# Expert stages in slabs of 512 columns with a ninth tile run in line, and TensorE passes ordered high half first

## The diff under test

E2 gets a stage of its own kind (Wide). An expert's width of 2816 is taken as five slabs of 512 and a last one of 256, gate and up each a group of four blocks of 128 by 1024 in a bank of its own, down a group of four (two for the last slab); the blocks of all tiles share six buffers in one sequence. The stage is written out without a loop. It runs nine tiles: the eight experts and, as the ninth, the first overflow tile, whose expert is read from the routed list; further overflow tiles still go to the dynamic loop. The scattered results of all nine tiles stay in four PSUM banks, and x is scaled and added once behind them, in place of one addition per expert and half. The list of overflow tiles is made inside the first step and no more ahead of it. In E0, E1 and E2 TensorE takes a block's passes with the high half first and waits for the low half only in front of its passes. The number of matmuls of 512 columns in one tile of E2 stays at 396.

```diff
-    caps, maxx, experts, units, lg_bank = (HALF, HALF + P), 7, 16, 2, 4
+    caps, maxx, experts, units, lg_bank, done = (HALF, HALF + P), 7, 16, 2, 4, 0
+    def __init__(self, tag, wg, wu, wd, layer):
+        self.tag, self.wg, self.wu, self.wd, self.layer = tag, wg, wu, wd, layer
+class Wide:
+    caps, maxx, experts, runs, units, slabs, lg_bank, done = (P,), 3, 8, 9, 11, 6, 4, 1
     def __init__(self, tag, wg, wu, wd, layer):
...
+    def steps_of(ph):
+        return [(e, n) for e in range(ph.runs) for n in range(ph.slabs)]
+    def full(ph, n):
+        return n < ph.slabs - 1
+    def unit_of(ph, e, n):
+        return ph.g0 + ph.units * e + 2 * n
+    def units_done(ph, e, n):
+        return unit_of(ph, e, n) + (2 if full(ph, n) else 1)
+    def slab_blocks(ph, e, n, part):
+        if part == 1 and not full(ph, n):
+            return []
+        count = (4 if full(ph, n) else 2) if part == 2 else 4
+        return [(e, n, part, kg) for kg in range(count)]
...
+        p.sequence = []
+        for i, (e, n) in enumerate(steps):
+            p.sequence += slab_blocks(ph, e, n, 0) + slab_blocks(ph, e, n, 1)
+            if i:
+                p.sequence += slab_blocks(ph, *steps[i - 1], 2)
+        p.sequence += slab_blocks(ph, *steps[-1], 2)
+        p.position = {b: k for k, b in enumerate(p.sequence)}
...
+    def wide_buffer(ph, block):
+        return plan[ph.tag].position[block] % 6
+    def wide_buffer_user(ph, block):
+        p = plan[ph.tag]
+        k = p.position[block] - 6
+        return p.sequence[k] if k >= 0 else None
     gu_fills, dn_fills = [0] * RING, [0] * RING
...
+    def load_wide(sp, ph):
+        p = plan[ph.tag]
+        def gate_up(w, e, n):
+            for part in range(2 if full(ph, n) else 1):
+                q, fill = p.gu_slot[e, n, part]
+                old = p.gu_at.get((q, fill - 1))
+                for half in range(2):
+                    k = slice(4 * half, 4 * half + 4)
+                    if old:
+                        sp.wait_ge(*wide_low(ph, *old, 2 * half + 1))
+                    elif half == 0 and p.prev_gu[q] is not None:
+                        wait(sp, *p.prev_gu[q])
+                    if full(ph, n):
+                        sp.dma_start(B.gu[q][:, k, :], w[part][:, k, 512 * n:512 * n + 512]).then_inc(s.gu_in[q], 16)
+                if not full(ph, n):
+                    for m in range(2):
+                        sp.dma_start(B.gu[q][:, :, FC * m:FC * m + FC],
+                                     w[m][:, :, 512 * n:512 * n + FC]).then_inc(s.gu_in[q], 16)
+        def down(w, e, n):
+            for half in range(2 if full(ph, n) else 1):
+                q, fill = p.dn_slot[e, n, half]
+                old = p.dn_at.get((q, fill - 1))
+                if old:
+                    sp.wait_ge(*wide_low(ph, old[0], old[1], 2, 2 * old[2] + 1))
+                elif p.prev_dn[q] is not None:
+                    wait(sp, *p.prev_dn[q])
+                r = 4 * n + 2 * half
+                sp.dma_start(B.dn[q][:], w[2][:, r:r + 2, :]).then_inc(s.dn_in[q], 16)
+        before_ = None
+        for e in range(ph.runs):
+            if e < ph.experts:
+                which = e
+            else:
+                sp.wait_ge(sem("routed"), ph.r + 1)
+                which = sp.value_load(B.xi[0:1, 0:1], min_val=0, max_val=ph.experts - 1)
+            w = [m[ph.layer, which] for m in (ph.wg, ph.wu, ph.wd)]
+            for n in range(ph.slabs):
+                gate_up(w, e, n)
+                if before_:
...
+    def pe_wide_gate_or_up(pe, ph, e, n, part):
+        for block in slab_blocks(ph, e, n, part):
+            b, kg = wide_buffer(ph, block), block[3]
+            pe.wait_ge(*wide_high(ph, *block))
+            for k in (2 * kg, 2 * kg + 1):
+                for m, x in enumerate((B.xehi, B.xelo)):
+                    pe.matmul(PS[:, part, :], x[e % 2][:, k, :],
+                              B.whi[:, b, (k % 2) * 512:(k % 2 + 1) * 512],
+                              start=(k == 0 and m == 0), stop=False, skip_group_check=True)
+            pe.wait_ge(*wide_low(ph, *block))
+            for k in (2 * kg, 2 * kg + 1):
+                mm = pe.matmul(PS[:, part, :], B.xehi[e % 2][:, k, :],
+                               B.wlo[:, b, (k % 2) * 512:(k % 2 + 1) * 512],
+                               start=False, stop=(k == KD - 1), skip_group_check=True)
+            mm.then_inc(s.gu_used, 1)
+    def pe_wide_turn(pe, ph, e, n):
+        pe.wait_ge(s.h_done, units_done(ph, e, n))
+        chunks = 4 if full(ph, n) else 2
+        for c in range(chunks):
+            mm = pe.transpose(PS[:, 1, c * P:(c + 1) * P], h_wide[:, c * P:(c + 1) * P], ident)
+        mm.then_inc(s.t_done, chunks // 2)
+    def pe_wide_down(pe, ph, e, n):
+        if n == 0:
+            wait(pe, s.y_lo, ph.j0 + e)
+        pe.wait_ge(s.ht_lo, units_done(ph, e, n))
+        for block in slab_blocks(ph, e, n, 2):
+            b, k = wide_buffer(ph, block), block[3]
+            pe.wait_ge(*wide_high(ph, *block))
+            for m, x in enumerate((hThi_wide, hTlo_wide)):
+                for c in range(2):
+                    pe.matmul(PS[:, 2 + c, :], x[:, k, :], B.whi[:, b, c * 512:(c + 1) * 512],
+                              start=(n == 0 and k == 0 and m == 0), stop=False, skip_group_check=True)
+            pe.wait_ge(*wide_low(ph, *block))
+            for c in range(2):
+                mm = pe.matmul(PS[:, 2 + c, :], hThi_wide[:, k, :], B.wlo[:, b, c * 512:(c + 1) * 512],
+                               start=False, stop=False, skip_group_check=True)
+            mm.then_inc(s.dn_used, 1)
...
+    def pe_wide_scatter(pe, ph, e):
+        pe.wait_ge(s.pickT_out, ph.j0 + e + 1)
+        pe.wait_ge(s.y_lo, ph.j0 + e + 1)
+        for t in range(NT):
+            for c in range(2):
+                for m, half in enumerate((B.yhi, B.ylo)):
+                    mm = pe.matmul(PS[:, 4 + 2 * t + c, :], B.PT[e % 2][:, t, :], half[:, c * 512:(c + 1) * 512],
+                                   start=(e == 0 and m == 0), stop=False, skip_group_check=True)
+        mm.then_inc(s.scattered, 2)
+    def pe_wide_phase(pe, ph):
+        pe_router(pe, ph)
+        pe.wait_ge(sem("x_lo"), NT * (ph.r + 1))
+        for half in range(2):
+            pe_wide_gather(pe, ph, 0, half, half)
+        pe_wide_pickT(pe, ph, 0, 2)
+        steps = steps_of(ph)
+        for i, (e, n) in enumerate(steps):
+            if i:
+                pe_wide_turn(pe, ph, *steps[i - 1])
+            if n == 0:
+                pe.wait_ge(s.xe_lo, ph.j0 + 2 * e + 2)
+                pe.wait_ge(s.pickT_out, ph.j0 + e + 1)
+            elif n in (2, 3) and e + 1 < ph.runs:
+                pe.wait_ge(s.xe_lo, ph.j0 + 2 * e + n + 1)
+            elif n == 4 and e + 1 < ph.runs:
+                pe.wait_ge(s.pickT_out, ph.j0 + e + 2)
+            pe_wide_gate_or_up(pe, ph, e, n, 0)
+            if n == 2 and e:
+                pe_wide_scatter(pe, ph, e - 1)
+            if i:
+                pe.wait_ge(s.ht_lo, units_done(ph, *steps[i - 1]))
+            pe_wide_gate_or_up(pe, ph, e, n, 1)
+            if n in (1, 2, 3) and e + 1 < ph.runs:
+                pe.wait_ge(s.silu, units_done(ph, e, n))
+                if n < 3:
+                    pe_wide_gather(pe, ph, e + 1, n - 1, 0)
+                else:
+                    pe_wide_pickT(pe, ph, e + 1, 0)
+            if i:
+                pe_wide_down(pe, ph, *steps[i - 1])
+        pe_wide_turn(pe, ph, *steps[-1])
+        pe_wide_down(pe, ph, *steps[-1])
+        pe_wide_scatter(pe, ph, ph.runs - 1)
+        pe_overflow(pe, ph)
...
+    def act_wide_block(act, ph, block):
+        src, landed, count = wide_raw(ph, *block)
+        act.wait_ge(landed, count)
+        old = wide_buffer_user(ph, block)
+        if old:
+            act.wait_ge(*wide_used(ph, *old))
+        nc.scalar.copy(B.whi[:, wide_buffer(ph, block), :], src).then_inc(s.dn_hi if block[2] == 2 else s.gu_hi, 1)
...
+    def act_wide_turned(act, ph, e, n, prev):
+        act.wait_ge(s.t_done, units_done(ph, e, n))
+        if prev:
+            last = slab_blocks(ph, *prev, 2)[-1]
+            act.wait_ge(*wide_used(ph, *last))
+        c = 4 if full(ph, n) else 2
+        nc.scalar.copy(hThi_wide[:, 0:c, :], PS[:, 1, 0:c * P].rearrange("p (k c) -> p k c", k=c)).then_inc(s.ht_hi, c // 2)
...
+    def act_wide_phase(act, ph):
+        act_router(act, ph)
+        steps = steps_of(ph)
+        for half in range(2):
+            act_wide_x(act, ph, 0, half, half)
+        act_wide_pickT(act, ph, 0, 2)
+        for i, (e, n) in enumerate(steps):
+            prev = steps[i - 1] if i else None
+            G, U = slab_blocks(ph, e, n, 0), slab_blocks(ph, e, n, 1)
+            D = slab_blocks(ph, *prev, 2) if i else []
+            nxt = steps[i + 1] if i + 1 < len(steps) else None
+            nG = slab_blocks(ph, *nxt, 0) if nxt else []
+            nU = slab_blocks(ph, *nxt, 1) if nxt else []
```

(182 more changed lines are left out.)

286 lines of the change are left out of this document (112 added, 174 removed).

## The computation

```python
def _swiglu(x, w_gate, w_up, w_down):
    return (jax.nn.silu(x @ w_gate) * (x @ w_up)) @ w_down

def _moe_swiglu(x, router_w, w_gate, w_up, w_down):
    B, S, D = x.shape
    t = x.reshape(B * S, D)
    logits = (t @ router_w).astype(jnp.float32)
    top_vals, top_idx = lax.top_k(logits, TOP_K)
    w = jax.nn.softmax(top_vals, axis=-1)
    combine = jnp.einsum('nk,nke->ne', w, jax.nn.one_hot(top_idx, N_EXPERTS_2, dtype=jnp.float32))
    out = jnp.zeros_like(t)
    for e in range(N_EXPERTS_2):
        out = out + combine[:, e:e + 1].astype(t.dtype) * _swiglu(t, w_gate[e], w_up[e], w_down[e])
    return out.reshape(B, S, D)
```

## Where the time went without the edit

| what | value |
|---|---|
| median of the timed runs | 2535.45 us (2534.3 to 2537.46) |
| the profiled execution's own time | 2532.43 us |
| its span | 2530.6 us |
| TensorE busy | 2328.5 us (92%) |
| VectorE busy | 1749.7 us (69%) |
| ScalarE busy | 1396.9 us (55%) |
| mean granted TensorE clock | 0.938 |
| DMA | 621.79 MB, mean 246 GB/s |

### One profiled run, no edit

One profiled execution on the slowest core, in us unless ns is written; L12 is line 12 of the kernel. 1 busy time (PEld: TensorE's weight loads), 2 busy tenths in 40 slices (PEclk: granted clock), 3 DMA queues, 4 the chain that ended last, 5 costly groups with the idle time before them and its releaser, 6 DMA issues.

```text
span 2530.6 us, 30617 instructions
## 1 busy us (share of the span) xinstructions
PE 2328.5 (92%) x11058; PEld 1827.1 (72%) x11058; DVE 1749.7 (69%) x2151; ACT 1396.9 (55%) x1847; POOL 26.3 (1%) x39
## 2 busy tenths in 40 slices
PE   7889999798999988897999798999999999999897
PEld 5777887686788866755887466888887887788543
DVE  2578999445899974525544466998997998899302
ACT  2448888233688853313443354777776777677200
POOL 0000000000000000010000000000000000000000
PEclk9979999898899998858999898999999999999799
DMA  7369998353899963205561107999998999999584
GB/s 258 106 223 358 354 359 313 110 184 116 311 347 355 354 213 112 67 29 183 188 214 50 55 1 255 366 326 326 367 366 301 366 353 309 346 359 311 186 268 165
DMA packets 406187, 621.79 MB, mean 246 GB/s; under 512 B 11828, under 2 KB 291604, under 8 KB 406040
## 3 DMA queue, kind: packets, MB, share of 16 engines
q1 hardware_dynamic: 399328, 606.56, 69.6%
q0 software_dynamic: 3408, 11.46, 1.3%
q10 hardware_dynamic: 3304, 1.78, 0.3%
HBM read 618.71 MB, written 1.06 MB: 245 GB/s over the span
## 4 chain that ended last, share of the span: by engine, by line
PE 68%; DVE 17%; DMA 5%; issue 5%; ACT 4%; SPq 0%; DVEq 0%; ACTq 0%
PE ps L455 21%; PE ps L485 10%; DVE block_lo L1076 8%; PE ps L1671 6%; PE ps L827 4%; DMA gu_raw<-moe_w_up 4%; PE ps L1666 3%; PE ps L1450 2%; PE ps L900 2%; PE ps L842 2%; ACT block_hi L965 2%; PE ps L858 1%; DVE y_lo L1102 1%; PE ps L1678 1%; PE ps L497 1%
## 5 line engine op out<-in xcount | busy, mean ns | idle before, releaser
L665 DVE TENSOR_TENSOR gu_lo<-gu_raw,gu_hi 128x1024 fp32r<-128x1024 f32 x396 | 467.2, 1221 | 79.0 <-ACT gu_hi L574 76.0
L574 ACT CAST gu_hi<-gu_raw 128x1024 fp32r<-128x1024 f32 x396 | 395.2, 1049 | 31.0 <-PE ps L455 16.5
L1076 DVE TENSOR_TENSOR block_lo<-gu_raw,block_hi 128x1024 fp32r<-128x1024 f32 x256 | 298.4, 1217 | 9.8 <-ACT block_hi L965 8.1
L455 PE MATMUL ps<-gu_hi,xe_hi 128*128 128x512 f32 x704 | 285.2, 405 | 10.6 <-DVE gu_lo L665 7.2
L455 PE MATMUL ps<-gu_hi,xe_lo 128*128 128x512 f32 x704 | 277.2, 394 | 0.0
L455 PE MATMUL ps<-gu_lo,xe_hi 128*128 128x512 f32 x704 | 276.4, 393 | 0.0
L965 ACT CAST block_hi<-gu_raw 128x1024 fp32r<-128x1024 f32 x256 | 252.5, 1050 | 10.8 <-PE ps L827 9.5
L679 DVE TENSOR_TENSOR dn_lo<-dn_raw,dn_hi 128x1024 fp32r<-128x1024 f32 x198 | 234.6, 1218 | 18.1 <-ACT dn_hi L581 18.0
L581 ACT CAST dn_hi<-dn_raw 128x1024 fp32r<-128x1024 f32 x198 | 200.2, 1048 | 24.3 <-PE ps L485 23.8
L827 PE MATMUL ps<-block_hi,pair_x 128*128 128x512 f32 x512 | 206.0, 402 | 0.0
L827 PE MATMUL ps<-block_lo,pair_x 128*128 128x512 f32 x512 | 202.4, 395 | 0.0
(11 more groups left out here) (417 smaller groups left out, 4219.3 us busy)
## 6 DMA issues: line engine op xcount, KB each, us to landing
gu_raw<-moe_w_gate SPq DMA_DIRECT2D x99, 1024.0 KB, 7.6
gu_raw<-moe_w_up SPq DMA_DIRECT2D x99, 1024.0 KB, 10.2
dn_raw<-moe_w_down SPq DMA_DIRECT2D x99, 1024.0 KB, 11.8
gu_raw<-w_gate SPq DMA_DIRECT2D x64, 1024.0 KB, 7.6
gu_raw<-w_up SPq DMA_DIRECT2D x64, 1024.0 KB, 7.6
dn_raw<-w_down SPq DMA_DIRECT2D x64, 1024.0 KB, 7.4
gu_raw<-even_w_in SPq DMA_DIRECT2D x12, 1024.0 KB, 10.9
gu_raw<-ffn_w_gate SPq DMA_DIRECT2D x11, 1024.0 KB, 5.4
```

Of the source, the lines that this page charges most:

```text
L455: mm = pe.matmul(gu_bank(t), left(ph, k, t, pa, b), (B.guhi, B.gulo)[pw][:, k, :], start=(k == 0 and n == 0), stop=(k == KD - 1 and n == 2 ...
L574: nc.scalar.copy(B.guhi[:, 2 * kg:2 * kg + 2, :], B.gu[q][:, 2 * kg:2 * kg + 2, :]).then_inc(s.gu_hi, 1)
L665: nc.vector.tensor_tensor(B.gulo[:, r, :], B.gu[q][:, r, :], B.guhi[:, r, :].bitcast(F32), SUB).then_inc(s.gu_lo, 1)
L1076: nc.vector.tensor_tensor(B.wlo[:, b, :], raw_block(ph, e, part, kg)[0], B.whi[:, b, :].bitcast(F32), SUB).then_inc(s.dn_lo if part == 2 e ...
```

## Expected

TensorE was taken to bound E2: from 1556.3, nine tiles of 98.7 us (888), less 4 for gathers, about 9 for the end, 2450, plus an 11 us tail, span 2461; expected 2464 us, range 2451 to 2484.

## Measured

New time over old: 0.9741, so faster.

The changed kernel took 2469.14 us (median of four runs, 2464.93 to 2475.52) against 2534.97 us for the kernel before (four runs beside it; the 2535.45 us of the table above is the median of the first three): a ratio of 0.9741, 95% interval 0.9718 to 0.9763. It is 66 us faster, and the predicted 2464 us was 5 us off. The profiled execution took 2468.39 us, its span 2466.4 us.

The account below looks back on a forecast made before the run.

Parts of the forecast that it names:

- An expert takes 98.7 us, and the change leaves its matmuls alone: E2's experts: a tile without a stall, all TensorE busy at full clock, keeps its 98.7 us after the change.
- The overflow tile falls from 155 us to 99 us, so 56 us go: Overflow tile behind E2's experts: run as ninth tile in line it falls from 155 to about 99 us; largest term.
- The loop costs 7 us at each end of a round and 2 us in the second expert, some 16 us: E2's loop: writing it out removes stalls of about 7 us in each of two rounds and 2 us, some 16 us.
- Moving the list of overflow tiles off the start of E2 gains 3 us and gives it back in a wait: Start of E2: moving the overflow list gains about 3 us, given back in a wait of the first step.
- About 9 us for the last tile's last turn, down product, scatter and the one addition: End of E2: the last tile's turn, down, scatter and one addition add about 9 us to the nine tiles.
- The low half stands in 30% of the chain in E0 and E1, the DMA is nearly full there, and the high half first gives 1 to 3 us: E0 and E1: taking the high half first should give 1 to 3 us for both stages together.
- The turns (the transposes of the hidden tile) ahead of the next gate block could cost 1.5 us each, 80 us in all: E2's 53 turns: TensorE waiting 1.5 us at each returns 80 us, time near 2543 us; slower given 0.02.
- The one by differences, 56 + 16 = 72 us: E2's gain as two savings: 56 us from the overflow tile, some 16 us from the loop's stalls.
- The one that gave the time: From 1556.3: nine tiles of 98.7, less 4, about 9 more, 2450; 11 us tail gives span 2461, 69 us less.

## Afterwards

### Why the prediction was right in its sum and wrong in its terms

The main cause of the gain is that the overflow tile (the tokens beyond the 128 that an expert's own tile holds) runs in line with the eight experts of the last stage, E2, in place of a dynamic loop of its own behind them. With this part alone undone the changed kernel took 2512.6 us in place of 2469.1 us, so it is worth 43.5 us by the medians (the two were timed beside different runs of the kernel before, whose medians lie 0.13% apart) and 44.1 us by the traces: 142.75 us in the dynamic loop, 98.65 us in line. The rest is the loop that was written out. By the lengths of E2 in the traces, one of each kernel: 1003.4 us before; 989.2 us with the experts written out but the loop's uneven use of the ring slots kept; 983.1 us with full rounds of the ring as well; 982.5 us with the slabs; 938.9 us with the ninth tile in line. That is 14.2 us for the loop, 6.1 us for the short rounds (the loop used only three of the ring's four slots in two of every six rounds), 0.6 us net for everything else in E2 that the change brings (slabs of 512 with loads in pieces of 2 KB, two additions to x in place of sixteen, the list of overflow tiles made later, the order of the passes), and 43.6 us for the ninth tile. The medians say the same in the large and less in the small: 12.6 us for the loop and 11.2 us for the short rounds, and the changed kernel with eight tiles is 4.8 us slower than the old one written out, with overlapping intervals (0.9891 to 0.9933 and 0.9875 to 0.9918). What the slabs are worth is thus not resolved.

**"An expert takes 98.7 us, and the change leaves its matmuls alone."** This is the step that carries the forecast, and it held. Six tiles in the middle of the stage take 98.65 us each with TensorE busy all the time.

**"The overflow tile falls from 155 us to 99 us, so 56 us go."** The cause was right, the size failed: it was 44 us. The stretch from 2361 to 2516 us in the kernel before, which was read as the overflow tile, begins with the closing of the eighth expert: its last down product, the scaling, the scatter and the additions, up to 2374.9 us. The chain of waits of the kernel before has the last addition, the gather of the overflow tile, and the layer norm behind it:

```profile
2373.71 1.23 DVE x L712
...
2376.49 7.10 PE ps L1415 x32
...
2519.35 2.48 DVE small L1538 x4
```

The kernel after has the same closing behind the ninth tile. The stretch that was read also ends 3.3 us early. The overflow tile itself takes 144.4 us (2374.94 to 2519.35, which is 155 - 13.9 + 3.3). It doesn't wait for its loads for long either, though the DMA moved only 224 GB/s there: with three quarters of the tile's loads left out the tile took 139.8 us and the kernel gained 5 us. The tile is bound by TensorE: eleven units (a unit is 256 of the hidden width of 2816) of 10.52 us are 115.7 us, since an fp32 matmul of 512 columns takes 0.86 us, where three passes on halves take 3 x 0.227 = 0.68 us. About 20 us more are its serial head and tail (gather, copies, transposes ahead of the first product; scaling, scatter, additions behind the last), which in line are 3.5 us of gather and 1.9 us of scatter between other products. What is left is some 4 us more in the first and the last unit, and 3 to 5 us of waits for loads.

**"The loop costs 7 us at each end of a round and 2 us in the second expert, some 16 us."** The cause was right, and so was the size for the stretch that was read: from the first expert's gather to the eighth's the kernel before takes 705.4 us, and written out with full rounds of the ring 689.2 us, 16.2 us less. As the loop's whole price it was short by 4: E2 gets 20.3 us shorter, since the eighth expert's end and the overflow tile take 2 us less each, and the kernel 24 us faster (the interval of the ratio, 0.9875 to 0.9918, holds 21 to 32 us). Why these two places gain is not shown. The loop branches back twice, and each time ScalarE's queue stands 3.1 us; TensorE then waits 3.6 us for the low half and runs its next twelve matmuls in 4.60 us in place of 2.77, with a mean granted clock of 0.69 over 4 us, between its levels of 1.2 and 2.4 GHz. The Trainium skill, page Advanced Engine Details and Errata, section Control Flow Timing, gives a compare-and-branch as about 108 ns. The trace shows 3.08 us at the loop's line before the next step of the queue, so by that figure the branch instruction itself is a small part of it. Whether the rest is the fetching of the loop's code, no run here shows.

**"Moving the list of overflow tiles off the start of E2 gains 3 us and gives it back in a wait."** It gave back more. The first gate matmul comes 2.2 us earlier (1554.1 against 1556.3 us), and TensorE then waits 5.0 us (1567.7 to 1572.7) for the first hidden tile. VectorE works through the list ahead of that tile; in the chain of waits the list takes 3.2 us, from 1566.45 to 1569.70 us, and the hidden tile starts at 1571.97:

```profile
1566.45 0.09 DVE router_t L1562
...
1569.61 0.07 DVE xi L1577
...
1571.97 0.69 DVE h L941
```

That is the only wait of TensorE in the profile between 1560 and 2440 us. The net is 2.8 us lost.

**"About 9 us for the last tile's last turn, down product, scatter and the one addition."** This term was too small. They take 12.9 us, from 2442.27 to 2455.14 us: a turn, two down blocks, 2.4 us of scaling on ScalarE and VectorE, a scatter of 2.8 us, two additions. These 3.9 us and the 2.8 us above, less some 1 us by which the nine tiles were shorter than reckoned, are about the 5.4 us by which the sum, 2461 us of span, missed the 2466.4 us.

**"The low half stands in 30% of the chain in E0 and E1, the DMA is nearly full there, and the high half first gives 1 to 3 us."** It gives nothing that these runs can tell: with the old order and waits put back the changed kernel took 2466.7 us against 2469.1. (The 30% were read in E0 alone.) In E0 two experts take 35.48 us in either order (in the chain of waits the same VectorE block starts at 342.82 and 378.30 us before, at 346.55 and 382.02 us after). The likely reason, which no run tests by itself, is that VectorE is 93% busy there, and TensorE's order doesn't let it make the next low half earlier. E1's 4.4 us go with the granted clock in its last 38 us, 0.87 or 1.00, and both lengths appear with both orders.

**"The turns (the transposes of the hidden tile) ahead of the next gate block could cost 1.5 us each, 80 us in all."** This rival did not come about. TensorE has down products of 2.7 to 5.4 us between the last up product and the turn, and in that time VectorE finishes the hidden tile. Only the first step, which has no down product, shows the wait.

The forecast thus had two sums. The one by differences, 56 + 16 = 72 us, is 7.5 us over E2's 64.5 us, and no further off only because its terms erred in opposite directions, 12 us too much for the tile and 4 us too little for the loop: that is luck. The one that gave the time, nine times the tile's pace with a head and a tail, 69 us less, is touched by neither error.

### What to carry to other kernels

Forecast a rebuilt stage from the pace of its undisturbed repetition times the count, plus head and tail, and not from the difference of two stretches: a stretch cut by eye carries work that both kernels have. A load that stands in the chain of waits with 9.7 of the 21.9 us of two units need not be the bound: add up the engine's own pieces of a unit first, and here they come to 10.5 of 11 us. A rare tile handled by separate general code pays a full serial head and tail and its own slower matmul form; here it was 44 us cheaper as one more round of the main sequence. The ninth round is written out, so it runs for an input without an overflow tile too; no run here has such an input, and by the pace of the other tiles its price there is estimated at about 99 us.

### What the runs showed of the hardware

- An fp32 matmul of 128 by 128 by 512 takes 0.86 us at full clock and has two records; one pass on fp32r halves takes 0.227 us. The product in three passes is thus 0.18 us cheaper than the fp32 one on TensorE, at the price of one cast (1.05 us) and one subtraction (1.22 us) per 128 by 1024 block on ScalarE and VectorE.
- A loop's branch back stopped ScalarE's queue for 3.08 and 3.15 us, and with the wait and the slower clock behind it cost some 7 us each time: the expert in which it falls took 106.0 and 106.4 us in place of 98.7.
- The last 38 us of stage E1 had a mean granted clock of 0.87 in three of seven profiled executions and of 1.00 in four; the stage was 4.4 us longer at the lower one. Both levels appeared with either order of passes.
- In the kernel after, three slices of the page show 385, 386 and 394 GB/s. The Trainium skill, page DMA: Bandwidth & Descriptors, section Specifications, gives about 358 GB/s as the limit of HBM for one core, and its section Bandwidth explains this as each core's share when both cores of the HBM domain stream. This kernel runs on one core, and its rate over these slices of 61.7 us is higher. It is no gain in E2, where one tile needs 351 GB/s at TensorE's pace.
